# Attention steps in another order: grouped heads' small context steps last, and two turn groups ahead of the scores behind a preparation

**Trace summary.** How to read it: one execution, slowest core, us unless ns; L and a number is a source line. 1 busy time by engine, 2 the same in 40 slices (tenths; PEclk the granted TensorE clock), 3 DMA queues, 4 the chain that set the end, 5 groups by cost and what they waited for, 6 DMA issues and landing times.

```text
span 4683.1 us, 46821 instructions
## 1 busy us (share of the span) xinstructions
PE 4501.9 (96%) x19044; PEld 2422.8 (52%) x19044; DVE 2380.1 (51%) x3952; ACT 1272.8 (27%) x2006; POOL 46.7 (1%) x66
## 2 busy tenths in 40 slices
PE   8998999999998999999999999999999999999997
PEld 3554566655444676544456745555544444444443
DVE  6466556633275556424982222333543555556554
ACT  2003445423004445323012312333300311110033
POOL 1000000000000000000000000000000000000000
PEclk9999999999999999999999999999999999999998
DMA  7200000021110000100111000000011211111112
GB/s 266 92 27 18 1 1 1 1 92 60 39 33 10 1 1 1 71 23 23 41 36 32 28 27 23 19 14 19 19 45 59 72 41 45 45 45 57 51 50 67
DMA packets 46319, 187.17 MB, mean 40 GB/s; under 512 B 4704, under 2 KB 4704, under 8 KB 44320
## 3 DMA queue, kind: packets, MB, share of 16 engines
q1 hardware_dynamic: 35040, 131.09, 8.7%
q0 software_dynamic: 11072, 53.15, 3.1%
HBM read 174.78 MB, written 9.44 MB: 39 GB/s over the span
## 4 chain that ended last, share of the span: by engine, by line
PE 91%; DVE 4%; ACT 3%; issue 1%; DMA 0%; POOL 0%; ACTq 0%; DVEq 0%; PEld 0%; PEldq 0%; SPq 0%; POOLq 0%
PE psum L2373 20%; PE psum L403 9%; PE psum L1214 7%; PE psum L1392 5%; PE psum L2053 5%; PE psum L1644 5%; PE psum L1242 5%; PE psum L689 5%; PE psum L1228 4%; PE psum L2327 3%; PE psum L1757 2%; PE psum L1747 2%; PE psum L2339 2%; PE psum L2069 2%; PE psum L1784 2%; PE psum L2096 1%
## 5 line engine op out<-in xcount | busy, mean ns | idle before, releaser
L2373 PE MATMUL psum<-arena 128*128 128x512 f32 x2184 | 937.9, 592 | 0.9 <-DVEq L386 0.9
L2373 PEld LDWEIGHTS psum<-arena 128*128 128x128 f32 x2184 | 414.8, 190 | 523.2 <-issue 521.9
L1214 PE MATMUL psum<-arena 64*128 64x512 f32 (+3 forms) x1200 | 393.6, 539 | 15.2 <-ACT arena L1169 14.1
L403 PE MATMUL psum<-arena 128*128 128x512 f32 (+1 forms) x1040 | 403.0, 550 | 1.4 <-DMA arena<-stream 1.4
L2678 DVE TENSOR_TENSOR arena<-arena,psum 128x512 f32<-128x512 f32 x280 | 192.5, 688 | 397.1 <-PE psum L2373 388.5
L1311 DVE TENSOR_REDUCE arena<-psum 128x1 f32<-128x1280 f32 (+1 forms) x216 | 290.7, 1367 | 114.9 <-PE psum L1214 114.9
L1228 PE MATMUL psum<-arena 128*128 128x128 f32 x1968 | 301.4, 280 | 26.0 <-ACT arena L1285 11.7
L1228 PEld LDWEIGHTS psum<-arena 128*128 128x128 f32 x1968 | 228.3, 142 | 178.9 <-issue 119.6
L403 PEld LDWEIGHTS psum<-arena 128*128 128x128 f32 x1040 | 197.4, 190 | 205.6 <-issue 198.0
L1280 ACT ACTIVATE arena<-psum,arena 128x1280 f32<-128x1280 f32 (+1 forms) x216 | 265.1, 1232 | 127.7 <-DVE arena L1311 127.6
L1285 ACT ACTIVATE arena<-psum 128x512 f32<-128x512 f32 x294 | 170.7, 596 | 321.2 <-PE psum L1228 320.8
(11 more groups left out here) (292 smaller groups left out, 5051.8 us busy)
## 6 DMA issues: line engine op xcount, KB each, us to landing
arena<-stream SPq DMA_DIRECT2D x228, 512.0 KB, 3.7
arena<-mod_t POOLq DMA_DIRECT2D x32, 512.0 KB, 4.6
arena<-mod_w POOLq DMA_DIRECT2D x4, 2048.0 KB, 26.3
arena<-stream SPq DMA_DIRECT2D x6, 1024.0 KB, 9.8
arena<-x SPq DMA_DIRECT2D x4, 1280.0 KB, 16.4
arena<-x POOLq DMA_DIRECT2D x2, 2048.0 KB, 19.2
x_mid<-arena POOLq DMA_DIRECT2D x2, 2048.0 KB, 8.7
arena<-x_mid POOLq DMA_DIRECT2D x2, 2048.0 KB, 19.5
```

What stands on the lines that cost most here:

```text
L403: last = nc.tensor.matmul(ps(slot * SLOT + c0, n), lhsT=sb(w + k * P, P), rhs=rhs(k, c0, n), start=k == 0, stop=k == nk - 1)
L1214: last = nc.tensor.matmul(ps(s * SLOT + c0, n), lhsT=q, rhs=keys, start=True, stop=True)
L2373: last = nc.tensor.matmul(ps(pair_bank(j, p), HALF), lhsT=lhsT(k), rhs=rhs(k), start=k == 0, stop=k == nk - 1)
```

**Starting point.**

- time, median of 3 runs: 4684.64 us (4683.93 to 4687.36)
- profiled execution, time: 4684.99 us
- profiled execution, span: 4683.1 us
- PE busy: 4501.9 us (96%)
- DVE busy: 2380.1 us (51%)
- ACT busy: 1272.8 us (27%)
- chain that ended last: PE 91%, DVE 4%, ACT 3%, issue 1%
- mean granted clock: 0.987

**Reference program.**

```python
def block_attention(q, k, v):
    ...
    def one_block(qi):
        s = jnp.einsum('bqgrd,bkgd->bgrqk', qi, k).astype(jnp.float32) * scale
        p = jax.nn.softmax(s, axis=-1).astype(v.dtype)
        return jnp.einsum('bgrqk,bkgv->bqgrv', p, v)

def hybrid_layer(...):
    ...
    o_mla = block_attention(q_mla, jnp.concatenate([k_mla, k_mla_c], axis=1),
                            jnp.concatenate([v_mla, v_mla_c], axis=1))
    ...
    o_gqa = block_attention(q_gqa, jnp.concatenate([k_gqa, k_gqa_c], axis=1),
                            jnp.concatenate([v_gqa, v_gqa_c], axis=1))
    ...
    if last:
        return x_new, ctx
    oc_mla = block_attention(mla_query(pc, mla_q_norm, mla_w_uq, None, None), k_mla_c, v_mla_c)
    oc_gqa = block_attention(gqa_query(pc, gqa_q_norm, None, None), k_gqa_c, v_gqa_c)
```

**Modification.** The six small grouped steps of layer 0 leave their places behind the eight big steps of each grouped pair and stand together at the end of the layer's attention. The step that follows a preparation (fifth step of latent pairs 0 and 1, in both layers, four steps in all) now turns two groups ahead of the next scores; with that its first two groups are moved by VectorE and the other three by ScalarE, where ScalarE moved groups 0, 2 and 4 and VectorE 1 and 3.

```diff
@@ -1104,8 +1104,10 @@
             for p in range(3):
                 for tile in range(QT):
                     steps.append((kind, p, tile, 0, TC // P, p + 1 if kind == "mla" and p < 2 and tile == 3 else None))
-                if l == 0:
+                if l == 0 and kind == "mla":
                     steps += [(kind, p, QT + j, QT, C // P, None) for j in range(C // P)]
+        if l == 0:
+            steps += [("gqa", p, QT + j, QT, C // P, None) for p in range(3) for j in range(C // P)]
         return steps
 
     def score_chunks(step):
@@ -1125,7 +1127,8 @@
 
     def turns_first(steps, u):
 
-        return 2 if u + 1 < len(steps) and steps[u + 1][0] == "gqa" else 0
+        grouped_next = u + 1 < len(steps) and steps[u + 1][0] == "gqa"
+        return 2 if grouped_next or (u and steps[u - 1][5]) else 0
```

**After the run.** Change in run time: -0.35%.

The changed kernel takes 4669.82 us (median of 6 runs, 4665.11 to 4671.46) against 4685.55 us before (6 runs, 4682.07 to 4687.36): a ratio of 0.9965 with a 95% interval of 0.9952 to 0.9978, 15.7 us less. A second comparison, on another occasion, gave 4668.81 us against 4686.0 us, ratio 0.9966 (0.9954 to 0.9978).

What follows compares the result with a forecast made beforehand. TensorE was taken to bound the attention, idle only at seams. Grouped pairs gave -4.3 us (-6.3 net, plus 2 for the clock), preparations -1.6 and -0.7 us: -6.6 us in sum, 4678.0 us, range 4673.0 to 4683.5.

Steps and rivals of the forecast that it cites:

- The direction: Whole kernel: 6.6 us less, most likely within 0.2% of before, on the faster side.
- the cost of the stretches where the small steps had stood: Two inner seams of layer 0's grouped pairs: each gives back 8.97 us, 17.9 us together.
- the terms for TensorE's clock: 2 us added for the run of small steps, 0.7 us taken off for slower scores behind the second preparation.
- the first part: Grouped pairs of layer 0: seams give back 17.9 us, four small steps cost 11.6 us, net -6.3 us before the clock.
- slow matmuls spared behind preparations: First scores behind the second preparation, 1.33 against 1.12 us: a shorter idle stretch may spare some, -0.7 us.
- a clock that might fall: Run of small steps at layer 0's end: TensorE idles more, its clock may fall and values delay VectorE, 2 us added.
- The strongest way to a slower kernel: Six end steps at some 5 us, slow output projection start, stalls on ScalarE's three moves: about 4695 us; slower by over 0.2%, chance 0.04.

Runs made afterwards that it cites:

- the four edited kernels: New step order only, 4675.77 us; early turns only, 4680.32 us; kernel before with idle turns filling waits, 4680.1 us; new order with those idle turns, 4672.42 us.

**Why the prediction was wrong: the clock was worth more than the waits.**

The forecast was 6.6 us less, 4678.0 us with a range down to 4673.0 us; the kernel took 4669.8 us, 15.7 us less. That is faster by over 0.2%, to which the forecast gave a chance of 0.19. The change acts at two places: small grouped steps no longer stand between the grouped pairs of layer 0 but at the end of the layer's attention, and behind a preparation of the next latent pair two groups are turned while TensorE would wait. The direction was right, and so was the cost of the stretches where the small steps had stood. What failed are the terms for TensorE's clock. Besides some slow matmuls within the first part, the forecast took 0.7 us off for slow matmuls spared behind preparations and added 2 us for a clock that might fall, 1.3 us of cost in sum. The traces show the clock giving back about 12 us, 2.8 us of them within the first part.

**The account.** TensorE's granted clock has two levels in these traces, full and half. The two traces of before spent 120.0 and 113.0 us at half rate, the two of the changed kernel 85.9 and 92.6 us. Half of such time is the most that it can cost, and half of the difference is 13.6 us, of 16.7 us between the mean spans (4681.6 and 4664.9 us). The timed runs say the same: their mean granted clock is 0.9869 over 41 runs of before and 0.9899 over 12 of the changed kernel. One minus the clock, times the span, is 61 us and 47 us, so up to 14 us of a gain of 16 us is clock. Stretch by stretch, averages of two traces each:

| | saved, us | of it plain | of it clock |
|---|---|---|---|
| small grouped steps moved to the end | 6.8 | 3.9 | 2.8 |
| four steps behind preparations | 4.9 | 0.7 | 4.2 |
| unchanged code | 5.1 | 0 | 5.1 |

**The seams of the grouped pairs: the stretch was right, but a good part of it is clock.** A seam is the place where TensorE goes from the last big step of a grouped pair through two small ones to the next pair. The forecast said that each of two seams costs 8.97 us more than two plain big steps and that four small steps more at the end cost 11.6 us: 6.3 us net. The traces show 2.86 us for each of the four, 11.44 us, and the attention of layer 0 behind the last preparation shrank from 334.10 to 327.46 us, by 6.6 us; with the order of the steps alone changed it took 327.46 us too. But the 8.97 us held 1.3 us of slow matmuls. The old seam had one wait of 2.2 us, and this is TensorE behind it and the window over the seam of pairs 0 and 1 before the change:

```profile
842.25 1.71 PE L1228 MATMUL psum<-arena 128*128 128x128 f32 x8 [2.22 <-ACT arena L1280]
```

```profile
840.00:848.00 8.00, 5.78 (x29) 3.59 (x28) 5.10 (x10) 2.86 (x5) 0.00 (x0) 0.79 0.01 2
```

The big step behind the wait took 9.49 us (842.25 to 851.74). In the second trace of the same kernel it took 8.23 us (841.35 to 849.58) at a granted clock of 1.00. Over the four traces with the old order the step behind a seam was slow in 7 of 8 cases, 9.49 to 9.87 us, which makes 2.4 us a trace. At full clock two seams cost 15.4 us more than plain steps, so the plain saving is 3.9 us, and the rest of the 6.6 to 6.9 us is clock. Not all of it is the change's: in the second trace of before 1.7 us of it stood in the big step at the start of the grouped part (9.92 instead of 8.22 us), behind a wait of 2.22 us that both kernels have.

The forecast then took back 2 us, since TensorE idles more among the small steps and its clock might fall. It did not fall there. The window over the six small steps of the changed kernel:

```profile
957.00:975.50 18.50, 13.90 (x130) 8.38 (x126) 13.66 (x47) 5.70 (x21) 0.00 (x0) 1.00 0.00 0
```

PE is busy 13.90 of 18.50 us, with waits of up to 0.78 us within the steps and one of 1.01 us ahead of the output projection, and the granted clock is 1.00. The output projection behind them began with a stretch at half rate in two of the four traces with the new order, but in neither trace of the changed kernel, and in three of the four with the old order. So nothing here ties it to the longer run of small steps.

**The preparations: the term for the clock was mis-sized seven times.** A preparation forms the next latent pair's queries and keys on TensorE; before the change TensorE then waits 2.57 us (layer 0) or 2.14 us (layer 1) for ScalarE's last move. The forecast counted 1.6 us for two turn groups moved into a wait that was there anyway, and 0.7 us for slow matmuls that might be spared. In the first trace of before three of the four steps behind such a wait ran slow. Here is the first score matmul behind one of them, and windows over the three:

```profile
1549.13 2.08 PE L1214 MATMUL psum<-arena 96*128 96x512 f32 x2 [2.14 <-ACT arena L1169]
```

```profile
644.00:648.00 4.00, 4.00 (x11) 2.17 (x11) 0.00 (x0) 0.60 (x1) 0.00 (x0) 0.57 0.00 0
...
1549.00:1553.00 4.00, 3.87 (x8) 2.06 (x9) 0.74 (x4) 0.68 (x2) 0.00 (x0) 0.57 0.00 0
...
1636.00:1641.00 5.00, 4.76 (x15) 2.88 (x16) 1.54 (x5) 0.79 (x2) 0.00 (x0) 0.69 0.00 0
```

Granted 0.57 over 4 us is 2.4 GHz for a part of the window and 1.2 GHz for the rest. One such stretch costs 1.68 us (24.51 against 22.83 us at full clock), three of them 5.0 us. The forecast had looked at the first score matmul behind the wait only (1.33 against 1.12 us), where the slow stretch had just begun, and at the two places of layer 0 alone, of which one was slow.

The cause was isolated with a kernel that keeps the old order and fills the wait with 16 turns that nobody reads: all four steps ran at clock 1.00, although nothing could start earlier. Over all traces, steps behind a preparation's whole wait of 2.14 to 2.57 us were slow in 10 of 12 cases, behind a wait filled with idle turns in 0 of 8, and behind the early turns in 1 of 12. The Trainium skill, "TensorE: Matmul & The Clock Gate", section "What's actually happening", states that the gate of TensorE's clock knows only two rates, full and half; the rows agree: two score matmuls take 1.02 us or, at their slowest, 2.08 us.

**The plain gain of the early turns is 0.7 us, not 1.6 us.** At full clock the step behind a preparation takes 22.83 us in layer 0 and 20.68 us in layer 1; with two groups turned first, 22.41 and 20.75 us. In layer 1 nothing is gained, as the second group waits for VectorE. DVE, then PE, behind the first later preparation of layer 1 in the changed kernel:

```profile
1529.86 2.46 DVE L1185 TENSOR_TENSOR arena<-arena 32x1024 f32<-32x1024 f32 x2
1532.36 0.29 DVE L1333 TENSOR_TENSOR arena<-arena,psum 128x128 f32<-128x128 f32 x1
1532.68 0.29 DVE L1335 TENSOR_TENSOR arena<-arena,psum 128x128 f32<-128x128 f32 x1
```

```profile
1530.61 0.60 PE L1231 MATMUL psum<-arena 128*128 128x128 f32 x4
1533.03 0.66 PE L1231 MATMUL psum<-arena 128*128 128x128 f32 x4 [1.82 <-DVE arena L1335]
1533.52 4.46 PE L1217 MATMUL psum<-arena 96*128 96x512 f32 x12
```

The second turn group goes to the bank that holds the last step's result, and VectorE frees it only behind the rotation of the queries (L1185). The scores start 12.04 us after the preparation's start; before the change they started 11.42 us after it, once ScalarE had moved the queries. In layer 0 ScalarE is the later one and the scores start at 13.57 us either way.

**What remains is in code that the change does not touch, and it is clock too.** The traces put 5.1 us of the saving into stretches that are the same in both kernels: 4257.0 and 4253.7 us before, 4249.6 and 4250.9 us changed. Their time at half rate fell from 102.9 and 95.9 us to 85.9 and 89.2 us, and half of that, 5.9 us, covers it. The forecast put this term at nothing. Why fewer drops of the clock fall there after this change stays open. The traces of the four edited kernels do not show that either edit alone does it (95.7 to 109.6 us at half rate in these stretches), and single stretches of identical code move by 3 us from trace to trace. Nor do the times show that the whole is worth more than its parts: 8.4 us with the new order alone and 4.7 us with the early turns alone make 13.1 us, against 15.7 and 15.9 us together, and the interval of each is 4 to 6 us to either side.

**The strongest way to a slower kernel did not come.** It would have needed small steps of 5 us and stalls on ScalarE's three moves. The small steps took 2.86 us, and the wait ahead of the fifth turn group behind a preparation was 0.25 us.

So the main cause of the 15.7 us is that TensorE runs at half rate for less time, mean granted clock 0.990 instead of 0.987, which is worth about 12 us. About 6 us of these are shown at the places that the change touches, where a single wait of 2.1 to 2.6 us is gone or broken up, and the rest lies in code that is the same in both kernels, where why the clock fell less often stays open. The waits that went away are worth 4.6 us by themselves: 3.9 us at two seams that no longer expose a maximum and an exponential ahead of a big step, and 0.7 us behind preparations.

**What to carry to other kernels.**

Price a wait of the bounding engine together with what follows it: here a 2.57 us wait carried a 1.68 us tail of slow matmuls in most traces, and breaking it up was worth more than the work moved into it. Compare whole steps (22.83 against 24.51 us), not the first instruction behind the wait, and do so at all places of that kind. Where a saving is measured in a trace, compare the granted clock of both sides as well: the seams gave back 6.6 us, of which only 3.9 us stand at equal clock. Steps too short to hide their own round trip did better here one after another, where each cost its round trip of 2.86 us and disturbed no long step; and before work is pulled ahead, look which engine frees its bank: VectorE's queue ate the gain in layer 1.

**What the runs showed of the hardware.**

Two things were not expected. A stretch in which TensorE was busy 13.90 of 18.50 us, in waits of up to 1.01 us, kept the granted clock at 1.00, while a single wait of 2.14 to 2.57 us behind a preparation was followed by a drop, to as low as 0.51 over 6.5 us, in 10 of 12 cases. The length of the wait doesn't decide it alone. Behind the 2.22 us wait at a grouped seam the clock fell in 7 of 8 cases, but behind the same 2.22 us at the start of the grouped part in only 2 of 8. Behind the preparation that opens the attention it fell in 3 of 8 after 2.57 us (layer 0) and in 1 of 8 after 2.14 us (layer 1). What sets these places apart was not tested.

And one kernel's traces differ by up to 3 us in a stretch of identical code, by such drops alone (58.85 against 56.01 us ahead of the first later preparation), so that a difference of 3 us between two single traces of this kernel says nothing before it is found at a place that the change touches.
